# Moving two thirds of an adaLN projection from the head of a hybrid decoder layer into its decode scan loop

## The diff under test

The ring's order of blocks now has the first 8 blocks of `w_ada`, then those of XBC and DTX, and then the other 16 of `w_ada`. The head computes only chunks 0 to 15 (`sh1`, `sc1`). Chunks 16 to 47 are computed two at a time, one block each, at the end of each of the 16 iterations of the decode scan; the six operations that finish `mod`, `A2` and `B2` come after the loop. The late parts have a scheduling key of their own, `mod2`.

```diff
-        B_ADA = [addblk(w_ada_d, 0, c * 256) for c in range(24)]
+        B_ADA = [addblk(w_ada_d, 0, c * 256) for c in range(8)]
         B_XBC = [addblk(w_in_d, 0, 4096 + c * 256) for c in range(6)]
         B_DTX = [addblk(wdtx_d, 0, c * 256) for c in range(4)]
+        B_ADA += [addblk(w_ada_d, 0, c * 256) for c in range(8, 24)]
...
-            for grp in range(3):
+            def ada_chunks(c0, ncks):
                 bk = nb()
-                for cl in range(16):
-                    c = grp * 16 + cl
+                for cl in range(ncks):
+                    c = c0 + cl
                     slot, key = wneed(B_ADA[c // 2])
                     cc = c % 2
                     mmg(pb[bk][:, cl * 32:cl * 32 + 17],
                         [(slot[:, kk, cc * 128:(cc + 1) * 128], cTb[:, kk, :]) for kk in range(8)],
                         r=[key, "cTb"], w=[f"pb{bk}"])
-                tt(mod[:, grp * 16:(grp + 1) * 16, :],
...
+                tt(mod[:, c0:c0 + ncks, :],
...
+            ada_chunks(0, 16)
             ts(mod[:, 8:16, :], mod[:, 8:16, :], 1.0, op0=ALU.add, r=["mod"], w=["mod"])
-            ts(mod[:, 32:40, :], mod[:, 32:40, :], 1.0, op0=ALU.add, r=["mod"], w=["mod"])
...
+            def ada_finish():
+                ts(mod[:, 32:40, :], mod[:, 32:40, :], 1.0, op0=ALU.add, r=["mod2"], w=["mod2"])
...
                 for h2 in range(2):
                     dma("act", nss_d[j, h2::2, :, :].rearrange("k p n -> p k n"), St[h2 * 64:(h2 + 1) * 64, :, :],
                         f"nss{sbuf_i}_{h2}", r=[f"St{sbuf_i}"])
+                ada_chunks(16 + 2 * j, 2)
+            ada_finish()
```

More of the change, by code:

```diff
@@ L325, in phases @@
                         r=[key, "cTb"], w=[f"pb{bk}"])
-                tt(mod[:, grp * 16:(grp + 1) * 16, :],
-                   pb[bk][:, :].rearrange("p (c x) -> p c x", x=32)[:, :, 0:17],
-                   bc(vecs[:, V_BADA + grp * 16:V_BADA + (grp + 1) * 16].unsqueeze(2), [128, 16, 17]),
-                   ALU.add, r=[f"pb{bk}", "vecs"], w=["mod"])
-            ts(mod[:, 8:16, :], mod[:, 8:16, :], 1.0, op0=ALU.add, r=["mod"], w=["mod"])
-            ts(mod[:, 32:40, :], mod[:, 32:40, :], 1.0, op0=ALU.add, r=["mod"], w=["mod"])
[L332 to L336, removed]
+                tt(mod[:, c0:c0 + ncks, :],
+                   pb[bk][:, 0:ncks * 32].rearrange("p (c x) -> p c x", x=32)[:, :, 0:17],
+                   bc(vecs[:, V_BADA + c0:V_BADA + c0 + ncks].unsqueeze(2), [128, ncks, 17]),
+                   ALU.add, r=[f"pb{bk}", "vecs"], w=["mod" if c0 < 16 else "mod2"])
+            ada_chunks(0, 16)
+            ts(mod[:, 8:16, :], mod[:, 8:16, :], 1.0, op0=ALU.add, r=["mod"], w=["mod"])
+            def ada_finish():
+                ts(mod[:, 32:40, :], mod[:, 32:40, :], 1.0, op0=ALU.add, r=["mod2"], w=["mod2"])
+                ts(mod[:, 16:24, :], mod[:, 16:24, :], 1.0, 1.0 / ALPHA, op0=ALU.add, op1=ALU.mult, r=["mod2"], w=["mod2"])
+                ts(mod[:, 40:48, :], mod[:, 40:48, :], 1.0, 1.0 / ALPHA, op0=ALU.add, op1=ALU.mult, r=["mod2"], w=["mod2"])
+                tt(A2[:], vecs[:, V_L1G:V_L1G + 8], mod[:, 32:40, 0], ALU.mult, r=["vecs", "mod2"], w=["A2"])
+                tt(B2[:], vecs[:, V_L1B:V_L1B + 8], mod[:, 32:40, 0], ALU.mult, r=["vecs", "mod2"], w=["B2"])
+                tt(B2[:], B2[:], mod[:, 24:32, 0], ALU.add, r=["B2", "mod2"], w=["B2"])
             if KSTOP < 2:
```

## The program it belongs to

```python
mod = (c @ w_ada + b_ada)[:, None, :]              # c: (n, 1024), w_ada: (1024, 6144)
sh1, sc1, g1, sh2, sc2, g2 = jnp.split(mod, 6, axis=-1)
u = x * (1 + sc1) + sh1
m, new_conv, new_ssm_conv, new_ssm = mixer(u, ...)  # in-projection, short conv, conv4 + SSD scan, out-projection
x = layer_norm(ALPHA * x + (1 + g1) * m, ln1_g, ln1_b)
v = x * (1 + sc2) + sh2
hid = jnp.square(jax.nn.relu(v @ w_up))
x = layer_norm(ALPHA * x + (1 + g2) * (hid @ w_down), ln2_g, ln2_b)
```

## Baseline

| stretch of the slowest core, us | what runs there | PE busy | DVE busy | POOL busy | PE clock | DMA share | GB/s |
|---|---|---|---|---|---|---|---|
| 0 to 50 | adaLN | 2.32 | 4.73 | 8.28 | 1.00 | 1.07 | 187 |
| 50 to 100 | adaLN | 8.11 | 0.88 | 13.11 | 1.00 | 1.22 | 142 |
| 100 to 150 | adaLN, then U | 3.48 | 2.31 | 4.38 | 1.00 | 0.98 | 165 |
| 890 to 910 | decode scan | 4.08 | 14.23 | 3.90 | 0.50 | 0.42 | 107 |
| whole span | | 1279.3 | 891.9 | 230.6 | | | 46 |

### One profiled run, no edit

How to read it: one execution, slowest core, us unless ns; L and a number is a source line. 1 busy time by engine, 2 the same in 40 slices (tenths; PEclk the granted TensorE clock), 3 DMA queues, 4 the chain that set the end, 5 groups by cost and what they waited for, 6 DMA issues and landing times.

```text
span 2042.2 us, 22271 instructions; the slowest of 8 cores (2024.0 to 2042.2 us)
## 1 busy us (share of the span) xinstructions
PE 1279.3 (63%) x7272; PEld 660.7 (32%) x7272; DVE 891.9 (44%) x1454; ACT 614.3 (30%) x1113; POOL 230.6 (11%) x239
## 2 busy tenths in 40 slices
PE   0107652555555555222787785994199999999961
PEld 0103222433443433000333332442044444444420
DVE  0006773344344344566454451225534444444445
ACT  0045662334333333100343341007630211203055
POOL 1200002221221222211000000000000000000000
PEclk9999885666666666555888897997599999999985
DMA  9991117000000000344112105520032323232013
GB/s 186 142 156 21 21 21 89 1 0 1 1 0 1 0 1 0 103 108 112 27 22 31 20 13 106 112 54 1 0 48 36 42 32 42 35 39 32 1 42 125
DMA packets 142433, 93.18 MB, mean 46 GB/s; under 512 B 7280, under 2 KB 132464, under 8 KB 141296
## 3 DMA queue, kind: packets, MB, share of 16 engines
q0 software_dynamic: 94640, 47.22, 19.2%
q1 hardware_dynamic: 30784, 36.14, 5.8%
q10 hardware_dynamic: 16896, 8.39, 1.7%
HBM read 121.15 MB, written 17.82 MB: 68 GB/s over the span
## 4 chain that ended last, share of the span: by engine, by line
PE 44%; DVE 22%; ACT 12%; issue 10%; DMA 8%; POOL 3%; DVEq 1%; ACTq 0%; POOLq 0%; SPq 0%
PE pb L235 37%; DVE s_R L216 13%; ACT s_R L213 10%; DVE s_R L226 7%; PE pb L558 6%; DMA s_wr<-w_ada 5%; POOL s_R L216 2%; ACT s_U L213 2%; DMA s_wr<-w_in 2%; DVE s_R L720 1%; PE pb L243 1%; DMA s_wr<-w_out 1%; DVEq L123 1%; DVE s_R L220 1%; DMA s_R<-xT 1%
## 5 line engine op out<-in xcount | busy, mean ns | idle before, releaser
L235 PE MATMUL pb<-s_R,s_wr 128*128 128x512 bf16 (+1 forms) x3200 | 573.6, 339 | 43.9 <-DVE s_R L216 27.2
L235 PEld LDWEIGHTS pb<-s_R,s_wr 128*128 128x128 bf16 x3200 | 267.6, 98 | 349.9 <-issue 50.3
L235 PE MATMUL pb<-s_U,s_wr 128*128 128x512 bf16 (+1 forms) x1504 | 294.3, 350 | 95.5 <-DVE s_R L226 37.9
L216 DVE TENSOR_TENSOR s_R<-pb,s_R 128x512 f32<-128x512 f32 (+3 forms) x256 | 188.9, 753 | 313.0 <-ACT s_R L213 152.4
L213 ACT ACTIVATE s_R<-pb 128x512 f32<-128x512 f32 (+4 forms) x278 | 163.5, 594 | 408.1 <-PE pb L558 153.7
L235 PEld LDWEIGHTS pb<-s_U,s_wr 128*128 128x128 bf16 x1504 | 126.9, 102 | 256.3 <-issue 143.0
L226 DVE SCALAR_TENSOR_TENSOR s_R<-s_R,s_vecs 128x512 f32<-128x512 f32 (+2 forms) x208 | 147.5, 710 | 135.8 <-ACT s_R L213 126.6
L213 ACT ACTIVATE s_R<-s_R 128x512 f32<-128x512 f32 (+7 forms) x225 | 136.3, 606 | 219.6 <-DVE s_R L216 170.5
L213 ACT ACTIVATE s_R<-s_R,s_vecs 128x512 f32<-128x512 f32 (+2 forms) x208 | 150.4, 724 | 147.2 <-DVE s_R L216 98.9
L216 POOL TENSOR_TENSOR s_R<-s_R 128x512 bf16<-128x512 f32 (+1 forms) x96 | 141.4, 1481 | 468.6 <-ACT s_R L213 325.1
L213 ACT ACTIVATE s_U<-pb 128x512 f32<-128x512 f32 (+1 forms) x160 | 78.8, 513 | 323.5 <-PE pb L235 320.6
(11 more groups left out here) (96 smaller groups left out, 766.9 us busy)
## 6 DMA issues: line engine op xcount, KB each, us to landing
s_wr<-w_ada POOLq DMA_DIRECT2D x24, 512.0 KB, 17.7
s_wr<-w_in POOLq DMA_DIRECT2D x18, 512.0 KB, 10.9
s_R<-xT SPq DMA_DIRECT2D x4, 2048.0 KB, 18.9
s_R<-sts SPq DMA_DIRECT2D x32, 256.0 KB, 3.8
nss<-s_R ACTq DMA_DIRECT2D x32, 256.0 KB, 3.6
s_U<-xT SPq DMA_DIRECT2D x8, 1024.0 KB, 5.2
s_wr<-w_up POOLq DMA_DIRECT2D x16, 512.0 KB, 6.1
s_wr<-w_down POOLq DMA_DIRECT2D x16, 512.0 KB, 5.8
```

The costliest lines, as they stand in the source:

```text
L216: S.op(eng, lambda e: e.tensor_tensor(out=out, in0=in0, in1=in1, op=op), r=r, w=w)
L235: last = e.matmul(out, lhsT=l, rhs=rr, start=(i == 0), stop=(i == n - 1))
```

## On the chip

New time over old: 0.9738, so faster.

The kernel with the change takes 1991.79 us (median of 11 runs), the kernel before 2050.21 us beside it (10 runs): a ratio of 0.9738, 95% interval 0.9718 to 0.9759. Some runs of either kernel fall into a slower state of the chip, and the ratio compares the fast runs alone, so it is not the quotient of the two medians. The change is faster by 2.6%; the prediction was about 2003 us, 2.2% less. The profiled execution has a span of 1987.2 us on its slowest core (core 4), against 2042.2 us (core 2).

The account below looks back on a forecast made before the run. The prediction took the head to be bound by w_ada transfers and the scan by VectorE's chain. It summed -55 + 5 + 2 + 3 = -45 us, from 2044 to 2054 us to about 2003 us; no range was given for the result.

Parts of the forecast that it names:

- The size of the head's gain: Head: 16 of 24 w_ada blocks leave, so U begins near 67 us, 55 us less; XBC 50 to 56 us earlier.
- The 64 us: Head: the time when the eighth w_ada block should be there, instead of the twenty-fourth at 119 us.
- The price in the scan: Decode scan: one small VectorE add per iteration, 4 to 5 us over the loop, plus 3 us allowed for GpSimd issuing loads.
- The added matmuls: Decode scan: 16 per iteration at 176 ns, 2.8 us, fitting on TensorE while VectorE works for over 5 us.
- The two errors of the sum: Head and scan terms of the forecast: -55 us at the head, 5 and 3 us returning in the scan.
- the predicted 45 us: Whole kernel: net saving after the head's gain and the costs in and after the scan, 2.2%.
- The partial loss that was called more likely: Whole kernel: losses leaving the gain just under 2%, called more likely than the slower outcome; no chance given.
- The six operations behind the loop: After the decode scan: six small operations on the path, about 2 us.
- That the transfers have room in the scan: Decode scan: each added transfer, 3.5 us of full DMA, joins a share of 0.42, prefetched four blocks ahead.
- The way to the slower side: Decode scan: weight transfers and issue delay state loads and scalings 4 us or more per iteration, 64 us, ending about 2065; no chance given.
- the pace of an iteration: Decode scan: VectorE's chain sets an iteration, 8.05 us from one spread matmul to the next.

## Afterwards

### Why the prediction was right

**The main cause** is that 16 transfers of w_ada, each 1 MB read and cast into a ring slot, no longer stand between the start of the kernel and the first XBC matmul. XBC starts at 94.9 us instead of 155.5 as a mean of the cores, 60.6 us earlier, and the span falls by 55.4 us (1978.3 from 2033.7); the kernel takes 1991.8 us, a ratio of 0.974 to the kernel before.

**That it is the transfers** was shown in three ways. With all the matmuls and small operations left at the head and only 8 blocks loaded, U still started at 62.5 us instead of 122.1, and the ratio was 0.971. With half the blocks put back to the head, U started at 92.2 us, almost in the middle of 61.3 and 122.1. And with all 24 blocks left at the head, but U freed from waiting for more than the first 8, U started at 61.4 us and XBC only at 144.9: 10.5 of the 60.6 us. A fence that waited for prefetched blocks held XBC back by 3.8 us more; the rest, 46 us, came only when the transfers left the head.

**The size of the head's gain.** The prediction said 55 us, from the eighth block at 64 us and the twenty-fourth at 119, one every 3.5 us; measured were 60.8 us at the start of U and 60.6 at XBC, for which 50 to 56 had been said. The 64 us was a misreading: the load issued at 49.96 us, which lands at 63.81, is the ninth block's, and the eighth was used at 61.29 in that same trace. As means of the cores the eighth block of the kernel before was used at 60.1 us and the twenty-fourth at 119.1, 59.0 us for 16 blocks or 3.7 each; 1.5 us more came from the finishing operations that left the head (from the last matmul's end to U 2.5 us before, 1.0 after, in the slowest cores). That term was too small by 6 us.

**The price in the scan.** The prediction allowed 4 to 5 us for VectorE's added adds and 3 for GpSimd's issuing; the scan as a whole grew by 0.9 us (135.9 to 136.8), which is within the spread of single cores (133 to 141 before). An add takes 183 ns, but it runs almost entirely behind the reduction ahead of it: from the start of the reduction to the start of the next scaling of B and C it is 1.24 us with the add, and was 1.13 without. The quickest iterations went from 7.95 to 8.05 us, 1.6 us over 16. This term was too large by some 7 us. The added matmuls, put at 2.8 us for each iteration, overlap one another and take 0.6 (9.6 us for all 256). The two errors of the sum go the same way, 13 us together; some 2 us were lost again in stretches for which nothing was forecast, and the predicted 45 us became 55 in the spans. The partial loss that was called more likely, a gain just under 2%, did not come.

**The six operations behind the loop** were put at about 2 us, which was right; the piece behind the last spread matmul grew by 2.2 us.

**That the transfers have room in the scan** was right, and so was that they would not be free for the state loads, whose landing time went from 3.8 to 6.7 us (median). The way to the slower side, a delay of 4 us or more in each iteration, did not come: with the transfers alone in the loop the scan took 135.4 us, with nothing added 134.6. Part of the reason is room: the prediction took 8.05 us for the pace of an iteration, but that was near the quickest, and in the slowest core of the kernel before they took 7.95 to 11.21 us, 8.9 on average. The state loads, each issued when the one before it has landed, fill this time with the change: one hop of their chain takes 8.6 us on average, and an iteration still 8.9. That it just fits is luck; whether more transfers would lengthen the loop was not tried. The rest is a trade that the prediction did not see. Before, the state often lands early enough for GpSimd's scaling of the next state to run beside VectorE's add of two SBUF operands, and one waits for the other. With the transfers the state lands later, VectorE sometimes waits for the scaling (7.7 us in all in the slowest core, was 2.8), but its add is undisturbed (19.6 us for 16, was 25.8). As means of the cores the wait grew by 3.7 us and the adds shrank by 4.9, so the two nearly cancel, which is luck too. Compute alone in the loop left the add at 1522 ns in the slowest core, transfers alone brought it to 1226: it is the transfers' timing that does it.

**What stays open.** The stretch from the first XBC matmul to the decode scan, in which neither work nor order changed except for what the ring prefetches, was 1.3 to 3.8 us longer in all kernels of the study than in the one trace of the kernel before. That takes back up to 3.8 us of the gain; why was not tried. TensorE's mean granted clock in the stretch was 0.717 in the kernel before and 0.715 in the change, moving between full speed and half; that goes the right way but shows no cause, and single cores spread from 673.7 to 678.3 us before and from 675.0 to 682.2 with the change. Also open is what sets the 3.7 us for a block at the head: the DMA engines were at a share of 1.22 there (50 to 100 us), but five slots and 17.7 us from issue to landing give 3.5 us for each block as well, and no kernel with a deeper ring was run.

### What to carry to other kernels

Count the bytes that must land before the first large phase can run, and ask of each block when it is first used: a weight that is first read 1000 us later can go into the transfer order of a phase whose DMA share is low, here 0.44, and the head of this kernel shortened by its transfer time, block for block. Look first at how that phase's own loads are chained: here they slowed from 3.8 to 6.7 us and just filled the loop. Splitting the dependency alone gives little while the same queue still carries the late blocks ahead of the ones that are wanted (0.995 here, 0.974 with the order changed too). A fence that counts all semaphores also waits for prefetches; here that delayed XBC by 3.8 us.

### What was not expected of the hardware

GpSimd's scaling of the state and VectorE's add of two SBUF operands do not run side by side. The timeline of the kernel before (start us, length us):

```profile
851.11 1.91 POOL L216 TENSOR_TENSOR s_R<-s_R 128x1024 f32<-128x1024 f32 x1 [3.26 <-DMA s_R<-sts]
851.82 2.28 DVE L216 TENSOR_TENSOR s_R<-s_R 128x1024 f32<-128x1024 f32 x1
...
871.81 1.23 DVE L216 TENSOR_TENSOR s_R<-s_R 128x1024 f32<-128x1024 f32 x1
...
875.57 1.91 POOL L216 TENSOR_TENSOR s_R<-s_R 128x1024 f32<-128x1024 f32 x1 [7.72 <-DMA s_R<-sts]
875.60 2.15 DVE L220 TENSOR_SCALAR s_R<-s_R,s_cst 16x512 f32<-16x512 f32 x1
...
902.31 0.47 DVE L220 TENSOR_SCALAR s_R<-s_R,s_cst 16x512 f32<-16x512 f32 x1
```

The add that begins 0.71 us after the scaling ends 1.08 us after it, and is recorded with 2.28 us; alone it takes 1.23. The small scaling of B and C, 0.47 us when alone, is recorded with 2.15 us when it begins with GpSimd's, and ends 0.27 us after it. The waiting is counted as busy time, so the add's mean of 1610 ns showed it and no idle time did.

The Trainium skill, page "SBUF — State Buffer", section "SBUF: two separate sides", says that VectorE and GpSimd share a port pair under an exclusive lock, which an operation of VectorE with two SBUF inputs, or in a two-port mode, takes against a GpSimd operation that reads SBUF, and that the one that comes second waits for the whole of the other. The trace agrees, with the 2.28 and 2.15 us above, to 0.2 us: started at the scaling's end, the two would have ended 1.23 and 0.47 us after it, and they ended 1.08 and 0.27 us after it.

The transfers of the head run at about the same pace whether TensorE uses their blocks for 16 or for 48 matmuls: U starts at 61.3 and at 62.5 us. And with two 2 MB loads of x from another queue among them, a block took 29.7 us from issue to landing (five are in flight), where its neighbours in the chain took 16.5 to 17.8.
